# One weight subtraction a layer moved from VectorE to GpSimd in a two-block transformer kernel

## The edit

For chunk 0 of the gate and up product in each layer, the low part of the second unit is computed on GpSimd, between the inverse roots for the two token blocks, and VectorE leaves that unit out. The low parts made on GpSimd are counted on a semaphore of their own, and TensorE and the loads wait for the one that belongs to the unit. The condition to start is the unit's high part.

```diff
+POOLED = [u["s"] for u in SPLIT if u["stage"][0] == "gu" and u["n"] == 0 and u["part"] == 1]
...
+        def low_ready(eng, u):
+
+            if u["s"] in POOLED:
+                eng.wait_ge(S["pool_lo"], POOLED.index(u["s"]) + 1)
+            else:
+                eng.wait_ge(S["lo_done"], u["s"] + 1 - sum(p < u["s"] for p in POOLED))
...
-                            sp.wait_ge(S["lo_done"], old["s"] + 1)
+                            low_ready(sp, old)
...
-            def rstds(n):
+            def pooled_low(layer):
+
+                u = SPLIT[POOLED[layer]]
+                w = u["kts"] * u["cols"]
+                slot = u["s"] % SPLIT_SLOTS
+                pool.wait_ge(S["hi_done"], u["s"] + 1)
+                nc.gpsimd.tensor_tensor(lo[:, slot, 0:w], raw_of(u, w), hi[:, slot, 0:w].bitcast(F32),
+                                        ALU.subtract).then_inc(S["pool_lo"], 1)
+
+            def rstds(n, layer=None):
                 for b in range(NB):
+                    if b and layer is not None:
+                        pooled_low(layer)
...
-                rstds(n + 1)
+                rstds(n + 1, layer)
...
+                    if u["s"] in POOLED:
+                        fed[0] += 1
+                        continue
 
                     dve.wait_ge(S["hi_done"], u["s"] + 1)
                     nc.vector.tensor_tensor(lo[:, slot, 0:n], raw_of(u, n), hi[:, slot, 0:n].bitcast(F32),
...
-                pe.wait_ge(S["lo_done"], u["s"] + 1)
+                low_ready(pe, u)
```

More of the change, by code:

```diff
@@ L362, in build @@
         mix_d wo_ps gu_ps silu_g hid_g dn_ps ph_done pl_done proj_ps proj_evac gate_ps sig_g gmul
-        edge_h edge_f edge_sum edge_var edge_rstd outs""".split()
+        edge_h edge_f edge_sum edge_var edge_rstd outs pool_lo""".split()
         S = {n: sem(n) for n in names}
         block = ctx.enter_context(nc.Block())
+        def low_ready(eng, u):
[3 more added lines that the diff above has]
+                eng.wait_ge(S["lo_done"], u["s"] + 1 - sum(p < u["s"] for p in POOLED))
         def product(eng, stage, n=0):
```

## What the kernel has to compute

```python
h = h + mix @ w_o[i]
hf = rms_norm_2(h, ffn_norm[i])
h = h + (jax.nn.silu(hf @ w_gate[i]) * (hf @ w_up[i])) @ w_down[i]
```

## Baseline

| what | value |
| --- | --- |
| time, median of 3 (lowest to highest) | 1086.03 us (1081.11 to 1088.49) |
| the profiled execution: time, span | 1080.96 us, 1079.2 us |
| mean granted TensorE clock, share of full | 0.988 |
| busy: PE, DVE, ACT, POOL | 1020.9, 605.2, 518.5, 24.0 us |
| chain that ended last, by engine | PE 76%, DVE 12%, ACT 5%, DMA 3%, issue 3% |
| stretch 440 to 505 us: PE busy, clock | 58.02 of 65.00 us, 0.95 |
| stretch 505 to 655 us: PE busy, clock | 150.00 of 150.00 us, 1.00 |

### Profiler output for the unedited kernel

How to read it: one execution, slowest core, us unless ns; L and a number is a source line. 1 busy time by engine, 2 the same in 40 slices (tenths; PEclk the granted TensorE clock), 3 DMA queues, 4 the chain that set the end, 5 groups by cost and what they waited for, 6 DMA issues and landing times.

```text
span 1079.2 us, 13850 instructions
## 1 busy us (share of the span) xinstructions
PE 1020.9 (95%) x5788; PEld 861.9 (80%) x5788; DVE 605.2 (56%) x691; ACT 518.5 (48%) x647; POOL 24.0 (2%) x47
## 2 busy tenths in 40 slices
PE   2899999999998999898999999999998999999996
PEld 1565669999997999887888888889987778888885
DVE  1469354444348648655545555664866555545565
ACT  2352456444554546644444444553665534444353
POOL 0000000000000000001000000000000100000000
PEclk9899999999999999999999999999999999999999
DMA  7886596655505543035555556535322545555531
GB/s 280 300 312 252 214 397 248 204 209 195 204 28 206 182 157 135 1 120 198 218 191 172 189 190 208 175 128 203 118 79 79 183 158 195 195 192 182 177 132 39
DMA packets 30585, 195.49 MB, mean 181 GB/s; under 512 B 3536, under 2 KB 5622, under 8 KB 9530
## 3 DMA queue, kind: packets, MB, share of 16 engines
q1 hardware_dynamic: 30524, 194.61, 50.7%
HBM read 193.54 MB, written 2.04 MB: 181 GB/s over the span
## 4 chain that ended last, share of the span: by engine, by line
PE 76%; DVE 12%; ACT 5%; DMA 3%; issue 3%; POOL 0%; SPq 0%; DVEq 0%; POOLq 0%; ACTq 0%
PE ps L1527 54%; PE ps L1885 9%; PE ps L1938 4%; DVE lo L1005 4%; ACT hi L570 2%; DMA raw<-stream 2%; DVE scratch L1328 1%; DVE scratch L1144 1%; PE ps L1623 1%; DMA scratch<-row_stack 1%; PE ps L1604 1%; PE ps L2159 1%; PE ps L2022 1%; ACT scratch L866 1%; PE ps L2136 1%
## 5 line engine op out<-in xcount | busy, mean ns | idle before, releaser
L1005 DVE TENSOR_TENSOR lo<-raw,hi 128x2048 fp32r<-128x2048 f32 (+4 forms) x140 | 316.1, 2261 | 254.6 <-ACT hi L570 254.5
L570 ACT ACTIVATE hi<-raw 128x2048 fp32r<-128x2048 f32 (+4 forms) x140 | 263.9, 1888 | 134.4 <-PE ps L1527 113.4
L1527 PE MATMUL ps<-hi,xh 128*128 128x512 f32 (+2 forms) x704 | 277.1, 394 | 12.9 <-DVE lo L1005 4.4
L1527 PE MATMUL ps<-lo,xh 128*128 128x512 f32 (+2 forms) x704 | 270.7, 384 | 0.0
L1527 PE MATMUL ps<-hi,xl 128*128 128x512 f32 (+2 forms) x704 | 270.6, 384 | 0.0
L1527 PEld LDWEIGHTS ps<-hi,xh 128*128 128x128 f32 x704 | 133.4, 189 | 49.6 <-DVE lo L1005 13.3
L1527 PEld LDWEIGHTS ps<-lo,xh 128*128 128x128 f32 x704 | 133.3, 189 | 25.3
L1527 PEld LDWEIGHTS ps<-hi,xl 128*128 128x128 f32 x704 | 133.7, 190 | 22.7
L1527 PE MATMUL ps<-hi,gh 128*128 128x512 f32 (+2 forms) x328 | 125.2, 382 | 0.0
L1527 PE MATMUL ps<-lo,gh 128*128 128x512 f32 (+2 forms) x328 | 124.6, 380 | 0.0
L1527 PE MATMUL ps<-hi,gl 128*128 128x512 f32 (+2 forms) x328 | 124.5, 380 | 0.0
(11 more groups left out here) (252 smaller groups left out, 1102.9 us busy)
## 6 DMA issues: line engine op xcount, KB each, us to landing
raw<-stream SPq DMA_DIRECT2D x142, 1024.0 KB, 4.9
scratch<-stream SPq DMA_DIRECT2D x22, 1024.0 KB, 7.0
raw<-stream SPq DMA_DIRECT2D x4, 1020.0 KB, 4.9
raw<-stream SPq DMA_DIRECT2D x4, 896.0 KB, 5.0
raw<-stream SPq DMA_DIRECT2D x2, 864.0 KB, 5.1
raw<-stream SPq DMA_DIRECT2D x2, 768.0 KB, 4.7
raw<-stream SPq DMA_DIRECT2D x2, 680.0 KB, 5.1
h<-x SPq DMA_DIRECT2D x2, 512.0 KB, 4.2
```

The costliest lines, as they stand in the source:

```text
L570: nc.scalar.activation(hi[:, u["s"] % SPLIT_SLOTS, 0:n], raw_of(u, n), ACT.Copy).then_inc(S["hi_done"], 1)
L1005: nc.vector.tensor_tensor(lo[:, slot, 0:n], raw_of(u, n), hi[:, slot, 0:n].bitcast(F32), ALU.subtract).then_inc(S["lo_done"], 1)
L1527: ins = nc.tensor.matmul(out, l, r, start=start and i == 0, stop=stop and i == 2, skip_group_check=skip)
```

## Forecast, written ahead of the run

TensorE, busy nearly throughout, was taken as the bound; it would resume at 488.8 us + D against 491.28 us, and D of 4.4 us costs 1.9 us a layer, 3.8 us in all. Forecast 1089.5 us, range 1084 to 1095.

## On the chip

New time over old: 1.0076, so slower.

The changed kernel takes 1090.52 us in the median of 13 executions (1085.90 to 1095.04), the kernel before 1081.51 us (also 13, 1078.92 to 1088.49). The ratio is 1.0076, with a 95% interval of 1.0051 to 1.0100: slower by 0.8%, which is about 8.2 us (0.0076 of 1081.51 us).

The account below looks back on a forecast made before the run.

Parts of the forecast that it names:

- GpSimd would start right after the high part and ahead of the gain multiplication: At each layer's turn to gate and up, idle GpSimd starts at about 486.4 us, before the gain multiplication at 487.80 us.
- the residual addition, with one operand in PSUM, passes: On VectorE at 486.54 us, the addition should not be held by GpSimd; holding it too would cost 5.4 us a layer.
- the gain multiplication would be held until GpSimd ends: On VectorE at 487.80 us, reading two SBUF operands, it waits out GpSimd's duration D; if not held, about 1085 us.
- the estimate of GpSimd's duration, 4.4 us: D, GpSimd's time for the moved subtraction, taken as the middle of its bounds; each layer loses above 2.5 us.
- wide bounds, 2.3 and 6.6 us: Limits on D: at least VectorE's 2.28 us, at most 6.6 us, scaled from GpSimd's 205 ns fill of 128 elements.
- the 1.23 us assumed: Term for the gain multiplication on VectorE, added in full after GpSimd ends: 1.23 us.
- the sum's term for the transposes, 1.09 us: TensorE's transposes of the second token block, after the held gain multiplication and 0.05 us: 1.09 us.
- the delay moves unchanged into the TensorE-bound rest: After TensorE resumes, each layer's 1.9 us delay, 3.8 us in all, carries in full to the kernel's end.
- The predicted loss to the resumption of the main matmuls: TensorE resumes at 488.8 us + D against 491.28 us before; with D at 4.4 us, 1.9 us lost a layer.
- the prediction's sum: TensorE's resumption: 486.4 us + D, plus 1.23 us gain, 0.05 us and 1.09 us transposes; 1.9 us lost a layer.
- the sum's own loss of 3.8 us: Whole-kernel loss from the late resumption of TensorE: 1.9 us a layer, 3.8 us in all.

## Looking back

### Why the prediction was right in direction and short in size

The main cause is the hold. GpSimd's subtraction, which came first, kept the gain multiplication on VectorE from finishing: 4.22 us in place of 1.23 us in layer 0, 4.22 us in layer 1. TensorE's transposes wait for it. With one operand of that multiplication read from PSUM, and GpSimd as slow as ever at 4.60 us, the multiplication took 1.22 us and the kernel's ratio to the one before was 0.9995 (0.9974 to 1.0017), against 1.0076 (1.0051 to 1.0100) for the change; that kernel leaves the residual out of one block's norm input, and the same edit with the subtraction on VectorE gave 1.0016 (1.0000 to 1.0032).

Point by point:

- That GpSimd would start right after the high part and ahead of the gain multiplication was right: 0.07 us after it, and 1.44 us ahead of the multiplication. So was that the residual addition, with one operand in PSUM, passes: 1.23 us.
- That the gain multiplication would be held until GpSimd ends was right, with the size: 3.0 us of hold forecast, 2.99 us measured. That the estimate of GpSimd's duration, 4.4 us, came near the 4.57 us measured is luck in part, since it was only the middle of wide bounds, 2.3 and 6.6 us; and the multiplication ended 1.09 us after GpSimd, not the 1.23 us assumed, which nearly makes up for the difference. The Trainium skill's figure of 4497 ns for such an operation on 2048 columns, GPSIMD Engine Reference, section "Elementwise — side-by-side cycle accounting", is nearer still: the trace agrees within 2%.
- The rule behind it is in the Trainium skill as well, SBUF — State Buffer, section "Who interferes with whom": a VectorE instruction with two SBUF inputs contends with a GpSimd instruction that reads SBUF, one with at most one SBUF input, outside the modes that use two ports, does not, and the order of issue decides who waits. The runs agree: 4.22 us with both operands in SBUF, 1.22 us with one in PSUM; and where VectorE came first, in the kernel before, it was GpSimd that took 2.24 us over one element, in place of 0.19 us for the other token block.
- The step that fell short is the sum's term for the transposes, 1.09 us, and with it the step that the delay moves unchanged into the TensorE-bound rest. The 1.09 us come from a row where TensorE had not stopped. After 2.85 us of idle time the transposes took 1.97 us in the changed kernel's first trace, at a granted clock of 0.50, and the 24 matmuls behind them 5.94 and 6.13 us, against 5.75 us before; the granted clock over 440 to 520 us fell from 0.96 to 0.91. The predicted loss to the resumption of the main matmuls was 1.9 us a layer, and 2.76 us were measured. With 12 additional matmuls a layer that kept TensorE busy through the hold, the transposes took 1.09 us, the 24 matmuls 5.50 us and the loss was 1.93 us, which is the prediction's sum. In layer 1 of a second trace of the changed kernel the clock stayed at 1.00 without them, and the loss was 1.92 us there (6.88 us from the end of the high part, against 4.96 us before).
- Further on, the 12 matmuls after the next wait ran mostly at half clock in both layers of both traces of the change (4.49 to 4.58 us), and at full clock in both layers of both traces with the additional matmuls (3.00 to 3.01 us). But this does not tie them to the long pause: without it they took 3.00 us in one layer and 4.58 us in the other in the kernel before, 4.58 and 4.57 us with the operand from PSUM, 4.55 and 4.54 us with that edit and the subtraction on VectorE, and 3.00 us in both layers with half of the unit on GpSimd.
- The 2.28 us taken from VectorE's queue bought nothing: its next operation on this path waited 1.90 us for ScalarE, which waited for the late transposes.

The forecast was 1089.5 us, 3.5 us above the 1086.03 us known then; the sum's own loss of 3.8 us would have given 1089.8 us. That 1090.52 us was measured, only 1.0 us away, is luck: the median of the kernel before came out at 1081.51 us, 4.5 us lower than the three executions known then had it, and the loss, 8.2 us by the ratio, was larger by 4.7 us than forecast. Measured again beside the other runs, the change's ratio was 1.0051, or 5.5 us.

At equal mean clock, by one straight line of time against clock through all executions, the loss is an estimated 4.5 us (3.9 to 5.0), and 4.1 us (3.6 to 4.7) with the additional matmuls: the second range includes the sum's 3.8 us, the first lies just above it. With the operand from PSUM, and with half of the unit on GpSimd, the loss is nothing that can be told from zero (-0.1 and -0.2 us, each to within 0.8 us). About 2 us more, between the means of all these executions, go with a lower mean clock. How much of that the pause causes, and how much is the variation that executions of the kernel before show too, the runs do not settle: with the additional matmuls the ratios were 1.0044 (1.0016 to 1.0073) and 1.0033 (1.0010 to 1.0055), which overlap with the change's intervals.

### What to carry to other kernels

Before moving an elementwise operation from VectorE to an idle GpSimd, look at what VectorE does in those microseconds: here the operation that read two SBUF operands, issued after GpSimd's, ended only 1.09 us after GpSimd's whole instruction, and as it stood on the path to TensorE this cost more than the operation taken away had. Reading one operand from PSUM kept it free (1.22 us), though in this kernel that leaves the residual out and so is a test and not a remedy. Giving GpSimd half the columns cut the hold from 2.99 to 0.86 us and gave no gain over the kernel before. In the profile a held operation shows as a long duration, not as idle time, so compare the duration of one form in the two traces.

### What the runs showed that had not been expected

The clock's part was not foreseen. A hold of 3 us on VectorE made TensorE idle for 2.85 to 2.89 us, and the transposes behind it ran at half clock in both layers of one execution (1.97 us each, granted clock 0.50), partly so in layer 0 of another (1.51 us, 0.68) and not in its layer 1 (1.09 us, 1.00, after 2.87 us of idle time). Twelve additional matmuls of 512 columns, 2.88 us of useless work in each layer, kept the transposes at 1.09 us in both layers of both traces and the kernel was no slower than the change without them (1.0044 and 1.0033 against 1.0076 and 1.0051).

GpSimd's subtraction took 4.57 to 4.62 us for 2048 columns and 2.41 us for 1024, about twice VectorE's 2.28 and 1.21 us.
